# One long weight subtraction on GpSimd, and another order of work in the first attention stage

**Profiler page.** One profiled execution on the slowest core, in us unless ns is written; L12 is line 12 of the kernel. 1 busy time (PEld: TensorE's weight loads), 2 busy tenths in 40 slices (PEclk: granted clock), 3 DMA queues, 4 the chain that ended last, 5 costly groups with the idle time before them and its releaser, 6 DMA issues.

```text
span 1541.0 us, 30160 instructions
## 1 busy us (share of the span) xinstructions
PE 1475.9 (96%) x10831; PEld 1449.1 (94%) x10831; DVE 641.2 (42%) x1144; ACT 638.2 (41%) x1110; POOL 720.0 (47%) x873
## 2 busy tenths in 40 slices
PE   6899999999999999999989999999999999999996
PEld 5788888899999999999979999999999999999996
DVE  6787778651111111111167788875511111111112
ACT  5667667443222222222236666664522222222211
POOL 4454444445555555545433332333455555555442
PEclk9999999999999999999999999999999999999998
DMA  4222122122222222222222222221222222222222
GB/s 170 81 80 73 63 77 71 60 66 89 82 82 82 82 82 82 75 90 75 78 95 64 89 80 71 75 69 56 83 82 82 82 82 82 82 79 76 89 82 78
DMA packets 41559, 123.78 MB, mean 80 GB/s; under 512 B 4625, under 2 KB 9233, under 8 KB 41505
## 3 DMA queue, kind: packets, MB, share of 16 engines
q1 hardware_dynamic: 41504, 123.06, 24.2%
HBM read 111.21 MB, written 11.83 MB: 80 GB/s over the span
## 4 chain that ended last, share of the span: by engine, by line
PE 80%; DVE 9%; issue 5%; ACT 3%; POOL 1%; DMA 0%; DVEq 0%; SPq 0%; ACTq 0%; POOLq 0%
PE ps L503 71%; PE ops L618 3%; PE tps L575 2%; DVE nmax L1317 1%; PE sps L554 1%; DVE pr L1336 1%; POOL w_lo L1129 1%; ACT qsw L848 1%; PE sps L559 1%; PE ops L608 1%; DVE pr L1332 1%; DVE acc L1251 1%; DVE nlr L1331 1%; DVE k L1298 0%; ACT pr L909 0%
## 5 line engine op out<-in xcount | busy, mean ns | idle before, releaser
L1129 POOL TENSOR_TENSOR w_lo<-w_raw,w_hi 128x256 fp32r<-128x256 f32 x780 | 584.5, 782 | 714.5 <-ACT w_hi L808 714.4
L503 PE MATMUL ps<-xh,w_hi 128*128 128x288 f32 x2176 | 485.1, 305 | 24.5 <-DVE xl L1528 11.1
L503 PE MATMUL ps<-xh,w_lo 128*128 128x288 f32 x2176 | 469.0, 297 | 0.0
L503 PE MATMUL ps<-xl,w_hi 128*128 128x288 f32 x2176 | 468.4, 297 | 0.0
L808 ACT ACTIVATE w_hi<-w_raw 128x1024 fp32r<-128x1024 f32 (+1 forms) x200 | 208.3, 1042 | 408.4 <-PE ps L503 405.4
L503 PEld LDWEIGHTS ps<-xh,w_hi 128*128 128x128 f32 x2176 | 349.3, 191 | 28.5 <-issue 26.4
L503 PEld LDWEIGHTS ps<-xl,w_hi 128*128 128x128 f32 x2176 | 353.0, 190 | 0.0
L503 PEld LDWEIGHTS ps<-xh,w_lo 128*128 128x128 f32 x2176 | 352.9, 190 | 0.0
L503 PE MATMUL ps<-hl,w_hi 128*128 128x288 f32 x704 | 151.2, 295 | 0.0
L503 PE MATMUL ps<-hh,w_hi 128*128 128x288 f32 x704 | 151.0, 295 | 0.0
L503 PE MATMUL ps<-hh,w_lo 128*128 128x288 f32 x704 | 151.0, 295 | 0.0
(11 more groups left out here) (169 smaller groups left out, 1783.2 us busy)
## 6 DMA issues: line engine op xcount, KB each, us to landing
w_raw<-w_units SPq DMA_DIRECT2D x184, 512.0 KB, 3.2
w_raw<-w_units SPq DMA_DIRECT2D x16, 384.0 KB, 3.0
xT<-x_in SPq DMA_DIRECT2D x8, 288.0 KB, 5.5
dk_out<-kf SPq DMA_DIRECT2D x8, 288.0 KB, 2.1
dv_out<-vf SPq DMA_DIRECT2D x8, 288.0 KB, 4.1
fk_out<-kf SPq DMA_DIRECT2D x8, 288.0 KB, 4.1
fv_out<-vf SPq DMA_DIRECT2D x8, 288.0 KB, 4.1
y_out<-yt SPq DMA_DIRECT2D x8, 288.0 KB, 2.3
```

The lines of the kernel that those rows point to most:

```text
L503: mm = nc.tensor.matmul(out[:, half, :], w[:, k, :], rhs[:, kt, half * HALF:(half + 1) * HALF], start=start and w is w_hi[slot] and rhs is ...
L1129: part = nc.gpsimd.tensor_tensor(w_lo[slot][:, k:k + 2, :], w_raw[slot][:, k:k + 2, :], w_hi[slot][:, k:k + 2, :].bitcast(F32), ALU.subtract)
```

**Old kernel.**

| | before |
|---|---|
| median of three runs | 1544.93 us |
| the profiled execution, its time / its span | 1542.75 / 1541.0 us |
| TensorE busy in the span | 1475.9 us (96%) |
| TensorE busy in 560 to 740 us, a feed-forward stretch | 180.00 us |
| VectorE, ScalarE, GpSimd busy | 641.2, 638.2, 720.0 us |
| `w_lo` on GpSimd, line 1129 | 780 instructions, 584.5 us, mean 782 ns |
| `pr` on VectorE, line 1336, shortest, median and longest | 0.354, 0.685 and 2.404 us |
| chain that ended last | TensorE 80%, VectorE 9%, issue 5%, ScalarE 3% |

**Task.**

```python
for i in range(2):
    hp, hs = rmsnorm(xp, norm_mix[i]), rmsnorm(xs, norm_mix[i])
    # i == 0: rope on q and k, 8 heads: a = softmax(q1 k1) - lam * softmax(q2 k2); o = rmsnorm(a v) * (1 - lam_init)
    # i == 1: 16 heads: softmax(q k / 8 + c_q - c_k), c = cumsum(log_sigmoid(forget))
    yp, kp, vp = mixer(hp, ...); ys, ks_, vs_ = mixer(hs, ..., caches of 256 past frames)
    xp, xs = xp + yp, xs + ys
    xp = xp + (silu(gate) * up) @ w_out          # of rmsnorm(xp) @ ffn_w_in[i], D_FF = 2816
    xs = xs + (silu(gate) * up) @ w_out
return rmsnorm(xp), rmsnorm(xs), new k, v, logf of both layers and groups
```

**Modification.** GpSimd's subtraction for a weight unit, four instructions over two slices each, becomes one over the whole unit. The ticks of the DIFF stage are other ones on all four engines: among others the last P transpose (`T`) goes from 82 to 85, the transpose of V (`VT`) from 8 to 0, the swap for Q (`SWAP`) from 75 to 67, the rotation of Q (`RQ`) from 83 to 93 and taking V from 98 to 94, ahead of the low part of Q (`QL`, 99). The FOX ticks stay.

```diff
--- before.py
+++ after.py
@@ -65,23 +65,23 @@
 
 TICKS = 4 * SLOTS
 PE_AT = {
-    DIFF: dict(S=[6, 6, 14, 22, 24, 36, 38, 52, 64, 65], T=[25, 37, 58, 74, 82], PVS=[40], PVP=[94], VT=8, SS=114),
+    DIFF: dict(S=[4, 4, 14, 20, 28, 36, 45, 46, 59, 60], T=[25, 37, 50, 80, 85], PVS=[39], PVP=[94], VT=0, SS=112),
     FOX: dict(S=[5, 11, 16, 18, 26, 38, 41, 48, 61, 68], T=[20, 26, 32, 39, 52, 55, 65, 74, 84, 93], PVS=[30, 66],
                PVP=[54, 101], VT=15, SS=-1)}
 ACT_AT = {
-    DIFF: dict(EXP=[5, 9, 13, 21, 33, 34, 42, 45, 56, 58], P=[22, 40, 50, 76, 90], V=11, OS=[82], OSH=[], O=[99],
-               SCALE=116, OH=121, W=[31, 81, 100], SWAP=[35, 75], KH=51, KH2=-1, QH=97),
+    DIFF: dict(EXP=[4, 8, 14, 20, 30, 37, 49, 49, 58, 64], P=[24, 36, 44, 74, 84], V=11, OS=[77], OSH=[], O=[92],
+               SCALE=109, OH=126, W=[35, 84, 93], SWAP=[42, 67], KH=52, KH2=-1, QH=91),
     FOX: dict(EXP=[5, 8, 16, 24, 34, 38, 53, 53, 65, 73], P=[15, 24, 29, 40, 45, 55, 71, 76, 84, 94], V=13, OS=[25, 66],
                OSH=[45, 71], O=[53, 94], SCALE=-1, OH=-1, W=[31, 72, 97], SWAP=[], KH=43, KH2=85, QH=81)}
 DVE_AT = {
-    DIFF: dict(MAX=[9, 12, 14, 14, 27, 31, 46, 52, 65, 67], W=[-1, 12, -1, 29, -1, 42, -1, 58, -1, 77], P=[30, 47, 72, 77,
-               77], OS=[101], OSL=[], OL=[], NORM=116, SPLIT=130, K=30, RK=54, KL=74, Q=60, RQ=83, QL=86,
-               AUG=-1, V=98),
+    DIFF: dict(MAX=[8, 11, 15, 18, 32, 34, 43, 55, 58, 68], W=[-1, 12, -1, 30, -1, 37, -1, 58, -1, 76], P=[33, 40, 62, 80,
+               84], OS=[90], OSL=[], OL=[], NORM=119, SPLIT=130, K=36, RK=57, KL=73, Q=69, RQ=93, QL=99, AUG=-1,
+               V=94),
     FOX: dict(MAX=[1, 9, 11, 12, 27, 32, 43, 47, 59, 62], W=[10, 11, 17, 24, 39, 50, 52, 60, 60, 81], P=[16, 22, 29, 41,
                49, 55, 69, 77, 82, 87], OS=[37, 65], OSL=[53, 74], OL=[54, 96], NORM=-1, SPLIT=-1, K=25, RK=-1,
                KL=50, Q=72, RQ=-1, QL=83, AUG=89, V=89)}
 POOL_AT = {
-    DIFF: dict(OSQ=96, VL=5, SIN=[29, 33], W=[6, 37, 38]),
+    DIFF: dict(OSQ=91, VL=1, SIN=[33, 38], W=[20, 50, 55]),
     FOX: dict(OSQ=-1, VL=12, SIN=[], W=[66, 70, 96])}
 LAST_TICKS = {DIFF: 131, FOX: 102}
 NORM0_AT = 3
@@ -1125,10 +1125,8 @@
                 pool.wait_ge(w_hi_done, val(u + 1))
                 if some(u - 1):
                     pool.wait_ge(w_used, val(u - 1))
-                for k in range(0, kts, 2):
-                    part = nc.gpsimd.tensor_tensor(w_lo[slot][:, k:k + 2, :], w_raw[slot][:, k:k + 2, :],
-                                                   w_hi[slot][:, k:k + 2, :].bitcast(F32), ALU.subtract)
-                part.then_inc(w_lo_done, 1)
+                nc.gpsimd.tensor_tensor(w_lo[slot][:, 0:kts, :], w_raw[slot][:, 0:kts, :],
+                                        w_hi[slot][:, 0:kts, :].bitcast(F32), ALU.subtract).then_inc(w_lo_done, 1)
 
             def times_sin(g, which):
                 pool.wait_ge(ps_swapped, val(g * 2 + (which + 1)))
```

**Effect.** The kernel now needs 1.8% more time.

The changed kernel took 1572.78 us (median of four runs, 1572.46 to 1573.77) against 1545.22 us before (median of four runs, 1542.75 to 1549.4): 1.8% slower, ratio 1.0177 with a 95% interval of 1.0154 to 1.0200. Forecast were 1535 us and a range of 1520 to 1552. The profiled execution took 1572.31 us, with a span of 1570.5 us. The one before took 1542.75 us, at the lower end of its runs, so the two spans lie 29.5 us apart and the medians 27.6.

What follows compares the result with a forecast made beforehand. TensorE was taken to bound the kernel, busy 1475.9 of 1541.0 us. The terms -13 - 3 - 3 + 6 + 3 gave -10 us, so 1535 us, 8 in 10 between 1520 and 1552.

Steps and rivals of the forecast that it cites:

- The wait at the last P transpose goes: First attention stage: of TensorE's 16.4 us waiting for VectorE's `ptl`, about 13 us go, as that transpose comes three ticks later.
- The waits for the exponentials: First attention stage, 40 to 330 us: of TensorE's 6.8 us waiting for the exponentials, 3 us go.
- The transpose of V, directly behind the product with V: First attention stage: it must wait for ScalarE to copy `ops` out, 0.9 us seven times, adding 6 us.
- VectorE stands until a GpSimd instruction ends: VectorE's scaling of `pr` waits for GpSimd's subtraction of about 2.9 us; 3 us counted in the second attention stage.
- Nothing in the feed-forward stages: Feed-forward stages: TensorE never idles from 560 to 740 us, so one long GpSimd subtraction is free there.
- The clock gives 3 us back: First attention stage: some 3 us of granted clock, which read 0.93 in 200 to 225 us, are gained.
- The strongest way to the other side: Both attention stages: subtraction blocks VectorE, 1 us in each of 16 groups; last-transpose waits only move; 1555 us; slower 0.24.
- the two gains of 3 us: First attention stage: 3 us less waiting for the exponentials and some 3 us of granted clock.

**Why the prediction was wrong.**

**The main cause.** The kernel became 1.8% slower because two parts of the change met. In the new order VectorE makes the low part of Q, two instructions with two inputs each in SBUF (the on-chip memory), at the time at which GpSimd subtracts for the next weight unit, and this is now one instruction of 2.35 us. VectorE's second instruction stood until it had ended: the pair took 3.67 us instead of 1.52. The first attention score of each of the eight DIFF groups, brought forward to tick 4 with one slice of projection between it and the transpose of V, waited 2.6 us for it, 20.7 us in all. Behind the wait TensorE ran at half clock, 5.4 us in the group shown. With this one subtraction of a group's three in four pieces the kernel took 1545.67 us (0.9996 of before), with all in pieces 1542.57 us (0.9972), and with the long ones kept but the first score two slices later 1550.87 us (1.0033). Part of the wait belongs to the new order alone: with all subtractions in pieces the first scores still waited 8.8 us in all, about 1 us each. That kernel was none the slower for it: other waits had gone, and the granted clock stayed at 1.00.

The runs beside each other, each as a ratio to the kernel before:

| ratio to before | subtraction in four | in one |
|---|---|---|
| old order | 1 | 1.0036 |
| new order | 0.9972 | 1.0177 |

Each part alone moves the time by under 0.4%. If they added up, both together would give 1.0008; the 1.7% above that, 26 us, is their meeting. The 1.0177 is from another series of runs than the other three, with its own runs of the kernel before (interval 1.0154 to 1.0200).

The Trainium skill, "SBUF — State Buffer", section "Who interferes with whom", states that a VectorE instruction with two SBUF inputs and a GpSimd instruction that reads SBUF contend for ports that they share, and that this is an exclusive lock: the one that issues first keeps it for its whole instruction. The trace agrees: VectorE's pair ended 0.6 us behind the end of the subtraction (158.59 against 155.63 + 2.35 = 157.98), and with four pieces in its place, 3.46 us in all, the pair took 1.96 us.

**Point by point.**

- *The wait at the last P transpose goes, 13 of 16.4 us.* Right in direction, too large: 7.0 us went (9.4 left). The last weighing, 1.59 us from 134.42 before, ran beside GpSimd's multiplication for the swap (row below). It still does, and takes 1.51 us with the new ticks; only TensorE comes to it later.

```profile
134.46 1.40 POOL L1135 TENSOR_TENSOR qsw<-qsw,sinr 128x576 f32<-128x576 f32 x1 [6.49 <-ACT qsw L848]
```

- *The waits for the exponentials, -3 us.* Too small: all 6.8 us left the list of waits.
- *The transpose of V, directly behind the product with V, +6 us.* Right: 5.2 us in seven groups, 0.69 to 0.78 us each. Missed was the first group, where it waited 4.0 us for V itself; with all subtractions in pieces that was 2.3 us.
- *VectorE stands until a GpSimd instruction ends.* The mechanism was right, and it is what cost the time, but it was placed wrongly. (The long subtraction itself took 2.36 us on average, not the 2.9 forecast.) The sum charged it 3 us in the FOX stage, where it cost nothing (the kernel was 29.4 us late ahead of it and behind it), and nothing in the DIFF stage. This is the step that failed: the new order was followed only for the waits seen in the old trace, at the P and V transposes. That the first score (tick 6 to 4), the rotation of Q (83 to 93) and its low part (86 to 99) moved against each other was not followed, nor that ScalarE's rounding of the third unit, which releases that subtraction, came forward (100 to 93). In the old trace the low part of Q ended only 0.25 us ahead of the start of the subtraction (142.59 against 142.84) and 0.10 us ahead of the first score (142.69), so there was no slack in either place. What the prediction put at nothing there measured 20.7 us of waits, and the clock behind them.
- *Nothing in the feed-forward stages.* Nearly right: each came out 1.2 us longer.
- *The clock gives 3 us back.* Wrong in sign. In 60 to 280 us the granted clock read 0.98 before, 0.93 with the change, and 1.00 with the new order and pieces. TensorE was busy for 15.7 us longer in the changed kernel than in that one, over the same 10831 matmuls: about half of the loss.
- *The strongest way to the other side, 1555 us.* It named the long subtraction blocking VectorE and priced it at 1 us in each of 16 groups. Its sum does not come out: 1544.93 + 16 + 6 is 1567 us (1561 with the two gains of 3 us kept), and not 1555. It also placed the loss in both attention stages. The DIFF stage lost 28.2 us over its eight groups, about 3.5 us each, since the wait was 2.6 us and the clock behind it came on top; in the FOX groups it was nothing.

That the clock is part of the price is shown by the run that kept the collision (the pair of instructions at 3.64 us) and put the first two scores at tick 9: the wait fell from 2.6 to 1.0 us, and with 10.2 us of idle time 11.1 us of busy time went, over the same matmuls. The Trainium skill, "TensorE: Matmul & The Clock Gate", section "HAM oscillation — how this bites in real kernels", describes a loop in which each wait for data, of about 3 to 5 us there, sends TensorE back to the lower clock, so that the price is paid again at every turn. The trace agrees, at a shorter wait: behind the 2.6 us wait of each of the eight groups there is a stretch of about 3 us or more at 0.50. In the first group that is no proof, as there the clock read 0.50 for some us in every kernel run here.

What stays open is the 0.36% that the long subtraction costs in the old order. In that run's profile TensorE's idle time was as before (65.5 against 65.1 us) and its busy time 5.6 us longer (1481.5 against 1475.9), with a granted clock of 0.96 against 0.98 in 60 to 280 us, so it shows as clock and not as a wait. But the profiled execution of the kernel before took 1542.75 us where the median of 26 runs of it was 1546.45, and the part that belongs to the change cannot be told from this.

**What to carry to other kernels.**

One long instruction on GpSimd is cheaper for GpSimd (2.36 us against four of 0.78) and dearer for VectorE, whose instructions with two SBUF inputs stand until it ends; leave it in pieces where such an instruction feeds TensorE. Merging it elsewhere brought no time here, and GpSimd had been busy for only 47% of the span: in the new order the kernel took 1542.57 us with every subtraction in pieces, and 1545.67 us with only the one beside the low part of Q in pieces. A reordering and a change of an instruction's length are to be priced together: list for each wait of the limiting engine what must be done by then in the new order, also where the old trace shows no wait. Price a repeated wait of TensorE with the clock behind it: against the new order with pieces the changed kernel had 16.4 us more idle time and 15.7 us more busy time for the same matmuls, so the clock about doubled the price. Waits of about 1 us cost no clock.

**What the runs showed of the hardware.**

- A wait of 2.61 us, 1.6 us of matmuls behind one of 0.69 us, was followed by a granted clock of 0.50 for over 5 us. Behind the seven waits of 2.25 to 2.35 us in the kernel before, at the last P transpose, the clock fell to 0.50 three times and stayed at 1.00 four times. With waits of about 1 us, as with the new order and pieces (all units or one) or with the later scores, the clock in 60 to 280 us stayed at 1.00.
- One GpSimd subtraction of 128x1024 took 2.39 us (median); four of 128x256 took 2.81 us when VectorE's low part of Q was already done, and 3.46 us with it between them, so the pieces make GpSimd wait as well.
- The cast of Q, with one SBUF input, was stretched too: 1.07 us beside a long subtraction, 0.46 us alone.
